# One page buffer instead of two in a joint projection and cache compression stage

## The edit

The two page buffers become one, and the semaphores of the two become one. The places of the groups move by at most one tile. The four pieces of group i are issued at the four tiles behind the place of group i - 1, one piece at each, and the first of them waits for group i - 1 to be summed (before: behind group i - 2, at every second tile). Group 0 is loaded at tiles 2 and 3, two pieces each, and now shares its buffer with the relative bias line, so its first piece waits for that line's store.

```diff
-CMP_AT = [5 + 11 * i // 2 for i in range(N_CMP)]
+CMP_AT = [6 + 27 * i // 5 for i in range(N_CMP)]
...
-        begin = CMP_AT[i - 2] + 1 if i >= 2 else (0, 3)[i]
-        apart = 2 if i >= 2 else 1
+        begin = CMP_AT[i - 1] + 1 if i else 2
         for j in range(NPG // PIECE):
-            steps.setdefault(begin + apart * j, []).append((i, j))
+            steps.setdefault(begin + (j if i else j // 2), []).append((i, j))
...
-        pg = [sb(f"pages{b}", [128, NPG, 2, PAGE]) for b in range(2)]
+        pg = sb("pages", [128, NPG, 2, PAGE])
...
-        early = pg[1][:].rearrange("p a k n -> p (a k n)")
+        early = pg[:].rearrange("p a k n -> p (a k n)")
...
-        s_pg = [sem(f"pages_loaded{b}") for b in range(2)]
+        s_pg = sem("pages_loaded")
...
                 def load_pages(i, j):
-                    b = i % 2
-                    if j == 0 and i >= 2:
-                        sp.wait_ge(s_done, ONE + i - 1)
-                    if i == 1 and j == 0:
+                    if j == 0 and i:
+                        sp.wait_ge(s_done, ONE + i)
+                    if i == 0 and j == 0:
                         sp.wait_ge(s_lo, 16)
                     pages = [sp.value_load(ptab[0:1, NPG * i + PIECE * j + x:NPG * i + PIECE * j + x + 1], min_val=0,
                                            max_val=d["cache_cmp"].shape[0] - 1) for x in range(PIECE)]
                     for x, page in enumerate(pages):
-                        sp.dma_start(pg[b][:, PIECE * j + x].rearrange("p k n -> p (k n)"),
-                                     d["cache_cmp"][ds(page, 1)].rearrange("a p k n -> (a p) (k n)")).then_inc(s_pg[b], 16)
+                        sp.dma_start(pg[:, PIECE * j + x].rearrange("p k n -> p (k n)"),
+                                     d["cache_cmp"][ds(page, 1)].rearrange("a p k n -> (a p) (k n)")).then_inc(s_pg, 16)
...
                 def chunk(i):
-                    b = i % 2
-                    pe.wait_ge(s_pg[b], ONE + 16 * NPG * (i // 2 + 1))
+                    pe.wait_ge(s_pg, ONE + 16 * NPG * (i + 1))
```

More of the change, by code:

```diff
@@ L437, in chunk @@
                                 mm = pe.matmul(cps[64 * g:64 * g + 64, 128 * kv:128 * kv + 128], wc[:, kv, l],
-                                               pg[b][:, :, g, 64 * kv + 4 * l:64 * kv + 4 * l + 4],
+                                               pg[:, :, g, 64 * kv + 4 * l:64 * kv + 4 * l + 4],
                                                start=(l == 0), stop=(l == L2 - 1))
```

## The computation

```python
def mixer_inputs(h, norm_mix, w_in, q_norm, k_norm):
    ...
    z = rmsnorm(h, norm_mix) @ w_in
    q, kc, vc, ks, vs, kw, vw, g, cb, cc, ch = jnp.split(z, points, axis=-1)
    ...

def compress(x_raw, pe, w):
    B, Tk = x_raw.shape[:2]
    xb = x_raw.reshape(B, Tk // CMP_BLOCK, CMP_BLOCK, N_KV, HEAD_DIM) + pe[:, None, :]
    return jnp.einsum('bnlgd,lde->bnge', xb, w)

def cmp_branch(q, kc_raw, vc_raw, q_pos, pe, w, k_norm_c, rel_bias):
    k = rmsnorm(compress(kc_raw, pe[0], w[0]), k_norm_c)
    v = compress(vc_raw, pe[1], w[1])
    ...

# in the layer, for the sample group
past_kc = cc_l[page_table, :, 0].reshape(bs, -1, N_KV, HEAD_DIM)
past_vc = cc_l[page_table, :, 1].reshape(bs, -1, N_KV, HEAD_DIM)
```

## Baseline

| | |
|---|---|
| time, median of 3 | 3907.86 us (3907.85 to 3908.12) |
| the profiled execution's own time | 3913.64 us |
| its span | 3911.8 us |
| granted TensorE clock over the span | 0.971 |
| TensorE busy (matmuls) | 3683.2 us, 94% |
| VectorE, ScalarE, GpSimd busy | 40%, 24%, 22% |
| page transfers | 512 of 128 KB, 2.2 us from issue to landing |
| first to last matmul record of the 16 page groups | 87.3 to 810.4 us |

### Its profile

How to read it: one execution, slowest core, us unless ns; L and a number is a source line. 1 busy time by engine, 2 the same in 40 slices (tenths; PEclk the granted TensorE clock), 3 DMA queues, 4 the chain that set the end, 5 groups by cost and what they waited for, 6 DMA issues and landing times.

```text
span 3911.8 us, 62825 instructions
## 1 busy us (share of the span) xinstructions
PE 3683.2 (94%) x23087; PEld 3095.9 (79%) x23087; DVE 1553.3 (40%) x3862; ACT 941.7 (24%) x2028; POOL 854.1 (22%) x1024
## 2 busy tenths in 40 slices
PE   7999999976899999985999999999999999999998
PEld 6888888864667777764888888888888888888887
DVE  4343433316766666531322244222343222532223
ACT  1000000003666666640210022100221011220012
POOL 1101010012443332231222222222222222222222
PEclk9999999987999999996999999999999999999999
DMA  7665555535555433245455556555565555645553
GB/s 235 181 193 169 181 166 154 159 109 145 169 156 139 109 101 98 71 120 181 137 152 152 152 166 176 152 152 151 164 189 144 153 151 172 165 138 153 151 152 105
DMA packets 367906, 592.82 MB, mean 152 GB/s; under 512 B 37668, under 2 KB 141364, under 8 KB 366429
## 3 DMA queue, kind: packets, MB, share of 16 engines
q1 hardware_dynamic: 358166, 574.56, 50.7%
q10 hardware_dynamic: 7967, 7.34, 0.8%
q0 software_dynamic: 1472, 6.90, 0.6%
HBM read 514.90 MB, written 78.50 MB: 152 GB/s over the span
## 4 chain that ended last, share of the span: by engine, by line
PE 51%; DVE 1%; ACT 1%; POOL 0%; issue 0%; DMA 0%; SPq 0%; DVEq 0%; POOLq 0%
PE ps_ty L1824 21%; PE ps_tz L1824 14%; PE ps_tx L1824 14%; PE ps_a L1757 1%; POOL h L1934 0%; DVE h_sums L1990 0%; PE ps_a L1773 0%; DMA w_ring<-in_w_proj 0%; ACT h_square L1879 0%; ACT h_gained L1867 0%; ACT p_projected L1889 0%; DVE p L2076 0%; DVE u L2061 0%; DVE h_sums L1991 0%; DVE h L2051 0%
## 5 line engine op out<-in xcount | busy, mean ns | idle before, releaser
L471 PE MATMUL ps_z<-x_gained,w_in_ring 128*128 128x257 f32 x2816 | 633.6, 385 | 27.6 <-DVE x_gained L512 22.3
L471 PEld LDWEIGHTS ps_z<-x_gained,w_in_ring 128*128 128x128 f32 x2816 | 537.4, 192 | 112.8 <-issue 31.4
L1824 PE MATMUL ps_tx<-ff,w_ring 128*128 128x257 f32 x1280 | 305.1, 380 | 7.8 <-DVE ff L1972 7.8
L1824 PE MATMUL ps_ty<-ff_sums,w_ring 128*128 128x257 f32 x1280 | 305.4, 380 | 0.0
L1824 PE MATMUL ps_ty<-h_sums,w_ring 128*128 128x257 f32 x1280 | 304.2, 379 | 0.2 <-issue 0.2
L1824 PE MATMUL ps_tx<-h_gained,w_ring 128*128 128x257 f32 x1280 | 303.3, 379 | 0.0
L1153 ACT ACTIVATE PT_pr<-ps_p 128x384 f32<-128x384 f32 (+4 forms) x576 | 257.3, 496 | 186.4 <-PE ps_p L1100 167.7
L1934 POOL TENSOR_TENSOR h<-h,u 128x257 f32<-128x257 f32 x192 | 135.4, 705 | 695.8 <-DVE u L2061 305.2
L1824 PEld LDWEIGHTS ps_tx<-ff,w_ring 128*128 128x128 f32 x1280 | 242.6, 190 | 44.4 <-issue 8.2
L1855 ACT ACTIVATE ff<-ff 128x257 f32<-128x257 f32 x256 | 107.0, 418 | 702.9 <-DVE ff L2005 702.9
L1824 PEld LDWEIGHTS ps_ty<-ff_sums,w_ring 128*128 128x128 f32 x1280 | 243.2, 190 | 36.8
(11 more groups left out here) (305 smaller groups left out, 5383.8 us busy)
## 6 DMA issues: line engine op xcount, KB each, us to landing
w_ring<-scratch_w_sums SPq DMA_DIRECT2D x640, 256.0 KB, 2.6
w_ring<-in_w_tail SPq DMA_DIRECT2D x480, 256.0 KB, 2.6
pages<-in_cache_cmp SPq DMA_DIRECT2D x512, 128.0 KB, 2.2
w_in_ring<-in_w_in SPq DMA_DIRECT2D x88, 512.0 KB, 4.5
w_blocks_pr<-in_w_tail SPq DMA_DIRECT2D x40, 1024.0 KB, 8.7
scratch_w_sums<-w_blocks_pr SPq DMA_DIRECT2D x40, 1024.0 KB, 5.3
x_gained<-in_xT SPq DMA_DIRECT2D x16, 514.0 KB, 7.4
ff<-scratch_mixT SPq DMA_DIRECT2D x8, 1028.0 KB, 7.2
```

The source lines that it names most:

```text
L471: mm = pe.matmul(o, wg[:, k] if name == "g" else wr[:, n % RING, k], aT[:, c % 2, k, h * HF:(h + 1) * HF], start=(k == 0), stop=(k == KT - 1))
L1824: mm = pe.matmul(bank[:, 0:HF], w[:, k], b, start=(name in ("P1", "P6", "P5") and k == 0), stop=(name in ("P2", "P4", "P3") and k == 3), s ...
```

## Measured

Slower: a run takes 1.2% more time than it did.

The changed kernel takes 3958.01 us (median of 4, 3953.05 to 3967.58); the kernel before, measured beside it, 3907.99 us (median of 4). The ratio is 1.0123, 95% interval 1.0109 to 1.0137: slower by 50 us. The profiled execution took 3953.05 us with a span of 3951.2 us, 39.4 us above the span before.

A forecast was written before the change was run, and what follows sets the result against it. The prediction took TensorE to set the stage's time, with SyncE not far behind. Waits of 18 us, clock 26 us and bias line 3 us make 47 us, less some 3 us: 44 us, so 3952 us, range 3920 to 3985.

The forecast's parts named there:

- the forecast of 44 us: Whole kernel: waits, lower clock and bias line cost 47 us, less some 3 us, so 44 us slower.
- the second buffer hid the refill: SyncE's queue: two buffers let it run ahead; with one, even page numbers are read only behind the previous group's end.
- the prices for the first part: SyncE beside TensorE: a piece takes 4.57 us of reading and 3.94 us of issuing; two tiles take 14.14 us.
- the refill, 37.5 to 38 us forecast: Between page groups: SyncE's reading and issuing take 35.3 us, landing 2.2 us more; some 38 with a store or slower piece.
- nine of 2 us, 18 us: TensorE in the nine gaps of five tiles: each waits about 2 us for pages, 18 us together.
- the clock, nine times 2.9 us, 26 us: TensorE behind each of the nine waits: a lower clock costs 2.9 us each time, 26 us together.
- 3 us, forecast for the first group's wait on the stored bias line: Before the first page group: it must wait for the stored bias line, another 3 us, an estimate.
- 3 us back at the ends of chunks: At a chunk's end: refills no longer stand beside the stores, which saves some 3 us.

## Afterwards

### Why it became slower by 50 us, and where the forecast of 44 us was off

The main cause: SyncE's serial work for a refill no longer fits between two page groups. A refill is four pieces of eight pages, one piece tied to each of the four tiles behind a group, and nine of the 15 gaps between groups have only five tiles. For a piece SyncE spends 4.6 us on reading eight page numbers and 4 us on issuing eight transfers; with the weights and stores between, the pieces came 9.0 to 10.6 us apart in the first gap of five tiles, and a tile of TensorE takes 7 us. With the table reading left out and all else as changed, the kernel took 3901.05 us, a ratio of 0.9969 (0.9956 to 0.9981) to the kernel before: no wait for pages is left. The changed kernel takes 3958.01 us, a ratio of 1.0123 (1.0109 to 1.0137).

The Trainium skill, page "Perfetto Trace Analysis", section 'What "DMA-bound" means', lists as its second kind a kernel bound by the issuing sequencer, whose track is then solid with DMA slices. The trace agrees as to the sequencer: half the bytes left 26.5 us of the 32.5 us of waits. But the track is not solid here: about half of a piece, 4.6 us, is reading of numbers, which shows as empty space between the slices.

Point by point:

- **Right: the second buffer hid the refill, and the one buffer puts its start behind the end of the group before.** In the first gap of five tiles the group ends at 103.37 us, the first page transfer goes out at 107.93, and TensorE then waits 5.69 us. But this names only part of the cause. With two buffers kept and only the new places and one piece a tile, the kernel still took 3931.57 us, ratio 1.0052 (1.0034 to 1.0069), and waited 22.4 us for pages; with the new places alone 3909.83 us, ratio 0.9996 (0.9985 to 1.0006). So one piece a tile, at these places, costs about 0.5%, and the single buffer about another 0.7% (1.0123 against 1.0052). The forecast had the prices for the first part, 9 us a piece against 7 us a tile, and did not see that with them two buffers would wait as well.
- **Undersized: the refill, 37.5 to 38 us forecast.** In the trace after it took 40.6 us in that gap: one reading lasted 5.3 us, a store and a slower piece lay between, and the last transfer landed 3.0 us behind the end of its issue, not 2.2. In the eight gaps of five tiles with a wait the refill took 38.6 to 43.5 us, and TensorE had 34.9 to 39.0 us of work. The waits came to 32.5 us in nine, where nine of 2 us, 18 us, were forecast. That there are nine is in part chance: one, of 0.8 us, lies in a gap of six tiles, and the ninth gap of five has none, as TensorE stood 5.36 us between two of its tiles and the refill caught up.
- **Oversized: the clock, nine times 2.9 us, 26 us.** The page matmuls took 12.1 us more in all. Seven groups took 8.8 to 9.5 us for 7.21; the one behind the wait of 5.69 us ran at a mean granted clock of 0.81, between the two levels' 0.5 and 1.0, so it began at 1.2 GHz and went to 2.4; its first matmul records took 421 ns, the usual is 273. Behind the waits of 0.76 and 1.98 us the groups took 7.21 us, and the granted clock of the second was 1.00. The forecast's 2.9 us came from two projection tiles behind a wait of 3.46 us and was carried over to page groups.
- **Did not arise: 3 us, forecast for the first group's wait on the stored bias line.** SyncE did wait 9.9 us for that store, but the first group, one tile later than before, began at 96.16 us with no wait.
- **Wrong sign: 3 us back at the ends of chunks, forecast because refills would no longer stand beside the stores there.** The waits between tiles there, which the profile calls "issue", went from 5.2 to 6.5 us. In the longer one VectorE waits for a store before it can copy a tile out. SyncE issued that store 5.5 us behind the start of the chunk's last tile (672.99 against 667.51), before the change 4.7 us (634.38 against 629.69): a piece with its reading still stands ahead of it. With the table reading left out it was issued 0.04 us behind that start (626.46 against 626.42), and TensorE did not wait there.

In sum the terms measured are 32.5 + 12.1 + 1.3 = 45.9 us, and the stage ends 46.0 us later. That the forecast of 44 us is near it is luck: the waits were taken 14.5 us too small and the clock 14 us too large.

On clocks the Trainium skill, page "TensorE: Matmul & The Clock Gate", section "HAM oscillation — how this bites in real kernels", says that waits for transfers between groups of matmuls can put every next group back to the lower clock. The trace agrees for seven of nine waits, those of 2.5 to 5.7 us.

Bytes are the smaller part: with half the bytes of each page and the second head's compressed keys and values left out, the kernel took 3944.46 us, ratio 1.0081 (1.0055 to 1.0107), its next stage began 9.3 us earlier, of the 44.3 us that the change cost there, and the last issue of a refill ended 37.5 us behind the group, as with all bytes. Reading the first piece's numbers ahead of the wait for the group before gave 3925.15 us, ratio 1.0036 (1.0022 to 1.0050), where I had expected nearly all of the time back: of the 4.6 us gained at the start only 1.4 were left at the last issue in the first gap of five tiles, because SyncE's next entry, a weight transfer, waits for the first tile to end.

The kernel without table reading was 11.6 us faster than the kernel before, and the next stage began 11.4 us earlier in its trace. Of these, 4.8 us are "issue" waits (0.4 us for 5.2), 4.7 us are projection matmuls (628.9 us for 633.6; the two tiles behind the longer wait took 14.04 us for 17.05), and 1.9 us are shorter waits at the start and before the next stage. By the order of the queue the reading then cost time in the kernel before as well, ahead of the stores at the ends of chunks; that kernel without the reading was not run.

Open: the new steps at the old places were not run, so how much of the 0.5% is the steps alone is not shown; nor is why some refills issue more slowly than others.

### What to carry to other kernels

Before a refill is packed closer, add up the issuing queue's whole time for one piece, reading of addresses included, and set it against the work of the compute engine beside it: a queue that needs 9 us a piece can't keep one piece for each 7 us tile, with one buffer or two. In a queue with one order, an early start is worth only what the next entry's wait leaves of it; look in its timeline for the entry behind the piece. When one buffer goes, take the reading of addresses off the path first: without it one buffer was enough here.

### What the runs showed of the hardware that I had not expected

Reading page numbers into registers cost SyncE more than issuing the transfers: in the trace before, 4.57 us for eight, 0.57 us each, against 3.94 us for issuing eight transfers of 128 KB. And in the changed kernel a wait of TensorE for pages of 0.8 or 2.0 us cost nothing beyond itself, while those of 2.5 to 5.7 us cost 1.6 to 2.3 us more through the clock. The length of the wait does not settle it alone: in the kernel before, a projection tile behind a wait of 1.73 us took 8.86 us, where 7.10 is usual, at a mean granted clock of 0.81.
